# A hybrid decoder step on one core: the taps of a 31-wide depthwise convolution moved to column-grouped fp32 products

## The chip, the cores and the metric

One core of one Trainium2 chip runs the whole program. The metric is the device time of one execution in microseconds (us); less is better. Engines go by their names in the profile: PE (TensorE matmuls), PEld (its weight loads), DVE (VectorE), ACT (ScalarE), POOL (GpSimd), SP (SyncE, which issues most DMAs).

## The reference

Four layers over 512 prompt tokens and 8 x 4 sample tokens, each a mixer and a SwiGLU feed-forward net, all float32, width 1024. The mixers are gated linear attention (layers 0 and 3), forgetting attention (layer 1) and a convolution module (layer 2). Only the last is touched:

```python
def conv_module(x, buf, w1, b1, wdw, bdw, lng, lnb, w2, b2):
    u = x @ w1 + b1
    a, g = jnp.split(u, 2, axis=-1)
    u = a * jax.nn.sigmoid(g)
    ext = jnp.concatenate([buf.astype(u.dtype), u], axis=1)
    y = lax.conv_general_dilated(ext, wdw[:, None, :].astype(u.dtype), window_strides=(1,), padding='VALID',
                                 dimension_numbers=('NWC', 'WIO', 'NWC'), feature_group_count=D_MODEL) + bdw
    yf = y.astype(jnp.float32)
    mu = jnp.mean(yf, axis=-1, keepdims=True)
    ...
    out = jax.nn.silu(yf).astype(x.dtype) @ w2 + b2
    return out, ext[:, -(CONV_WIDTH - 1):, :]
```

The width is 31 taps; each channel has its own 31 weights, so y[t, c] is the sum over w of ext[t + w, c] * wdw[w, c].

## The kernel before, in words

Activations lie transposed: 1024 channels are 8 tiles of 128 partitions, 544 tokens (512 prompt, 32 sample) along the free axis. Every engine has a program of its own, written out in order; semaphores join them.

The convolution layer (`conv` of each engine) has these stages.

- **The projection w1.** 16 weight tiles of 128 x 1024 pass through a ring of four. For each, ACT rounds it to a high half (`high`, L2394), DVE subtracts to get the low half (`low`, L1632), PE multiplies (48 matmuls, L832 in `split_mm`). The halves have two slots, so a block's halves are made while the block before it is multiplied. The first four blocks belong to `stage_start`; twelve follow in `project_in`. After each pair of blocks DVE forms one channel tile of ext (`gates`, `inputs`, L2252 to L2271) in `ext_p`, 30 + 512 columns, and signals `conv_in`.
- **The taps.** Channel tiles 0 to 4 are done by DVE, one multiply-add of 128x512 per tap (L2284 the first, L2287 the other 30). `some_taps(6)` puts six of them behind each weight tile's `low`; the rest come after the sample tokens (L2309 to L2315). Channel tiles 5 to 7 are done by PE: for each tap a 128x128 diagonal matrix, written by ACT from the identity (L2824, 93 in all), times 512 shifted columns of `ext_p`, in fp32, 31 products added up in one PSUM bank (L1538). ACT copies the bank to `dw` (L2839).
- **The mean.** PE adds the eight tiles over the channels with a matrix of ones (`mean_sum`, L1546). In between it turns the last 30 rows, the new convolution state (L1559, L1565), which ACT copies and stores (L2848, L2853, L2649). Then follow centring, the deviation, silu, and the projection w2 (`project_out`).

```python
                todo = [(m, w) for m in DVE_TILES for w in range(CW)]
...
                for n in range(RING, 2 * KD):
                    low(n % RING, KD, s0 + n + 1)
                    if n >= 7 and n % 2 == 1:
                        gates((n - 3) // 2)
                        inputs((n - 3) // 2)
                    some_taps(6)
```

SP issues the loads in the order of its program: four of w1, the old state (L685), twelve more of w1, then w2 (L506 throughout), each after the ring slot is free.

Of the kernel before, what the change touches and what calls it, by code (L numbers as in the profile page):

```python
# [14 lines left out]
P = 128  # L15
RING = 4
# [32 lines left out]
def build(nc, T_in, T_out, depth=4):  # L49
# [38 lines left out]
    with ctx:  # L88
# [233 lines left out]
        st_new = part(0, KD * DB * CB).rearrange("p (k b w) -> p k b w", k=KD, b=DB)  # L322
        cs_rows = part(KD * DB * CB, 2 * D, SR).rearrange("p (r n) -> p r n", r=2)
        cp_rows = part(C0, D, CB)
# [5 lines left out]
        DVE_TILES, PE_TILES = (0, 1, 2, 3, 4), (5, 6, 7)  # L330

        def diag(m, w):

            if m == PE_TILES[0]:
                return part(C2 + w * P, P)
            home = yT if m == PE_TILES[1] else hT
            return home[:].rearrange("p k t -> p (k t)")[:, w * P:(w + 1) * P]
# [13 lines left out]
        ihi_done = sem("ihi_done")  # L351
# [17 lines left out]
        xsq_done = sem("xsq_done")  # L369
# [31 lines left out]
        conv_done = sem("conv_done")  # L401
        sample_done = sem("sample_done")
        diag_done = sem("diag_done")
# [95 lines left out]
        def _(sp):  # L499
# [179 lines left out]
            def conv():  # L679
                w1 = w_view(conv_w1[0])  # L680
                halves = (w1[:, :, 0:D], w1[:, :, D:2 * D])
                for n in range(2 * KD):
                    if n == RING:
                        sp.wait_ge(blk_done, t.blk)
                        sp.dma_start(st_rows, state_conv[0].rearrange("(r b) w n -> (b w) r n", r=2))\  # L685
                          .then_inc(rows_in, 16)
                    load(halves[n % 2], KD, 0, n // 2, n % RING, wlo_done, t.split + n + 1 - RING)
# [129 lines left out]
        def _(pe):  # L817
# [699 lines left out]
            def conv():  # L1517
                stage_start(i_hi)

                pe.wait_ge(rows_in, 16)  # L1520
# [9 lines left out]
                wait_banks()  # L1530

                for a, m in enumerate(PE_TILES):
                    bank = 2 + 2 * a
                    pe.wait_ge(conv_in, m + 1)
                    for w in range(CW):
                        if w % 8 == 0:
                            pe.wait_ge(diag_done, a * CW + min(w + 8, CW))
                        last = pe.matmul(acc[:, bank, :], diag(m, w), ext_p[:, m, w:w + SEQ],  # L1538
                                         start=(w == 0), stop=(w == CW - 1))
                    last.then_inc(acc_full[bank], 1)  # L1540
                    t.use(bank)

                def mean_sum(k, first, last):

                    for h in range(2):
                        ins = pe.matmul(acc[:, h, 0:HALF], ones[:], dw[:, k, h * HALF:(h + 1) * HALF], start=first, stop=last)  # L1546
                    return ins

                pe.wait_ge(sample_done, 1)
                for i, k in enumerate(DVE_TILES[:-1]):  # L1550
                    pe.wait_ge(conv_done, i + 1)
                    mean_sum(k, i == 0, False)
                for a, k in enumerate(PE_TILES):
                    pe.wait_ge(pe_taps, a + 1)
                    mean_sum(k, False, False)

                wait_banks((2, 4, 6))
                for k in range(KD):
                    last = pe.transpose(acc[0:CB, 2 + k // 4, (k % 4) * P:(k % 4 + 1) * P], ext_p[:, k, SEQ:EP], ident[:])  # L1559
                last.then_inc(acc_full[2], 1)  # L1560
                t.use(2)
                pe.wait_ge(packed, 1)
                for r in range(2):
                    for k in range(KD):
                        last = pe.transpose(acc[0:SR, 4 + 2 * r + k // 4, (k % 4) * P:(k % 4 + 1) * P],  # L1565
                                            st_new[:, k, r * HB:(r + 1) * HB, :].rearrange("p b w -> p (b w)"), ident[:])
                    last.then_inc(acc_full[4 + 2 * r], 1)
                    t.use(4 + 2 * r)

                pe.wait_ge(conv_done, len(DVE_TILES))  # L1570
                mean_sum(DVE_TILES[-1], False, True).then_inc(acc_full[0], 1)
# [44 lines left out]
        def _(dve):  # L1616
# [622 lines left out]
            def conv():  # L2239
                b0, s0 = t.blk, t.split  # L2240
                stage_start(2, 0, i_hi, (1, 3, hT))
                for k in range(KD):
                    t.use(2 * (k % 4))
                step(dve.memset(ext_p[:, :, 0:CB], 0.0))
# [32 lines left out]
                todo = [(m, w) for m in DVE_TILES for w in range(CW)]  # L2277

                def some_taps(n):

                    for m, w in todo[:n]:
                        dst, src = dw[:, m, 0:SEQ], ext_p[:, m, w:w + SEQ]
                        if w == 0:
                            ins = dve.tensor_scalar(dst, src, tap_scale(m, w), vcol("bdw", m), ALU.mult, ALU.add)  # L2284
                        else:
                            stepped()
                            ins = dve.scalar_tensor_tensor(out=dst, in0=src, scalar=tap_scale(m, w), in1=dst,  # L2287
                                                           op0=ALU.mult, op1=ALU.add)
                        if w < CW - 1:
                            step(ins)  # L2290
                        else:
                            ins.then_inc(conv_done, 1)
                    del todo[:n]

                for m in range(2):
                    gates(m)
                    inputs(m)
                for n in range(RING, 2 * KD):
# [4 lines left out]
                    some_taps(6)  # L2303
# [13 lines left out]
                some_taps(len(todo))  # L2317
                t.blocks(2 * KD, uses=KD // 2)
                for bank in (2, 4, 6):
                    t.use(bank)  # L2320

                t.use(0)
                dve.wait_ge(acc_out[0], t.out[0])
                for b in (2, 4, 6):
                    t.use(b)
# [51 lines left out]
        def _(act):  # L2377
# [422 lines left out]
            def conv():  # L2800
# [18 lines left out]
                diags = [(m, w) for m in PE_TILES for w in range(CW)]  # L2819

                def some_diags(n):

                    for m, w in diags[:n]:
                        act.activation(diag(m, w), ident[:], ACT.Copy, scale=tap_scale(m, w)).then_inc(diag_done, 1)  # L2824
                    del diags[:n]

                for n in range(RING, 2 * KD):
# [6 lines left out]
                some_diags(CW)  # L2834
                t.blocks(2 * KD, uses=KD // 2)
                for a, m in enumerate(PE_TILES):
                    bank = 2 + 2 * a
                    act.wait_ge(acc_full[bank], t.full[bank] + 1)
                    act.activation(dw[:, m, 0:SEQ], acc[:, bank, :], ACT.Identity, bias=vcol("bdw", m))\  # L2839
                       .then_inc(pe_taps, 1)  # L2840
                    act.wait_ge(pe_taps, a + 1)
                    act.nop().then_inc(acc_out[bank], 1)
                    t.use(bank)
# [3 lines left out]
                act.wait_ge(acc_full[2], t.full[2] + 1)  # L2847
                act.activation(cp_rows, acc[0:CB, 2:4, :].rearrange("p b n -> p (b n)"), ACT.Copy).then_inc(acc_out[2], 1)  # L2848
                t.use(2)
                for r in range(2):  # L2850
                    bank = 4 + 2 * r
# [4 lines left out]
                for b in (2, 4, 6):  # L2856
                    act.wait_ge(acc_out[b], t.out[b])
                store(cv_p[0, 0], cp_rows, nat_out)
                store(cv_s[0].rearrange("(r b) w n -> (b w) r n", r=2), cs_rows, nat_out)

# [17 lines left out]

                squares(0, range(KD))
# [6 lines left out]
                act.wait_ge(nat_out, 16 * (PT + 7))  # L2886
# [64 lines left out]
```

## Time and profile before

| | us |
|---|---|
| median of 3 runs | 3280.67 (3279.5 to 3286.32) |
| span of the profiled execution | 3283.3 |
| busy: PE | 3108.0 (95%) |
| busy: PEld | 2866.0 (87%) |
| busy: DVE | 1454.4 (44%) |
| busy: ACT | 1089.4 (33%) |
| busy: POOL | 174.6 (5%) |

The profile is of one execution, and the page gives its span, from the first to the last instruction. An engine's busy time is the union of its instructions' durations; matmuls are pipelined, so their durations overlap and what one costs is read from the distance of starts. An fp32 matmul leaves two records of each kind (62 for 31 products). "Idle before" in a row names who ended a wait.

### The profile page before, as it was taken

The page shows a single profiled execution, that of the slowest core. Times are in us where ns is not written, and L with a number is a line of the kernel's source. Part 1 is how long each engine was busy: PE and PEld are TensorE (multiplying, and loading weights), DVE is VectorE, ACT ScalarE, POOL GpSimd, SP SyncE. Part 2 cuts the span into 40 slices and gives each one's busy share as a digit, 9 for nine tenths or more (in the row PEclk, how much of TensorE's full clock was granted, in tenths as well). Part 3 has the DMA queues.
Part 4 walks back from the last instruction along what each step waited for, and adds up shares of the span by engine and source line. Part 5 has one row for each costly group of instructions (what it writes and reads, how often), then busy time and mean ns, then how long its engine had stood idle before and what let it go on. Part 6 is the DMA issues. An engine that isn't in the chain of part 4 may idle for free.

```text
span 3283.3 us, 63238 instructions
## 1 busy us (share of the span) xinstructions
PE 3108.0 (95%) x26547; PEld 2866.0 (87%) x26547; DVE 1454.4 (44%) x2121; ACT 1089.4 (33%) x1630; POOL 174.6 (5%) x274
## 2 busy tenths in 40 slices
PE   7998999999999999889999989899999999899998
PEld 7888999999966666689999884789999888899998
DVE  3546444333451211254442499664432454644422
ACT  3433222232275444442222341532222343322222
POOL 1001000014000000010000100010000100100001
PEclk9998999999989999899999999999999999999999
DMA  4133233323215999722333220222332213333331
GB/s 115 58 103 109 85 89 96 90 67 78 77 68 201 376 388 392 289 69 85 89 98 89 64 64 13 59 71 84 89 99 83 65 58 103 111 89 89 95 93 46
DMA packets 472464, 368.11 MB, mean 112 GB/s; under 512 B 24745, under 2 KB 436830, under 8 KB 472316
## 3 DMA queue, kind: packets, MB, share of 16 engines
q1 hardware_dynamic: 459248, 349.25, 33.1%
q10 hardware_dynamic: 11020, 16.22, 1.4%
q8 instruction: 111, 1.82, 0.2%
q0 software_dynamic: 2048, 0.53, 0.2%
q14 instruction: 37, 0.30, 0.0%
HBM read 348.68 MB, written 17.26 MB: 111 GB/s over the span
## 4 chain that ended last, share of the span: by engine, by line
PE 81%; DVE 11%; ACT 5%; issue 2%; POOL 2%; DMA 0%; SPq 0%; ACTq 0%; POOLq 0%; DVEq 0%
PE acc L832 62%; PE acc L1382 3%; DVE big L2287 3%; PE acc L1351 2%; PE acc L1423 2%; PE acc L864 2%; DVE h_lo L1680 1%; POOL xT L812 1%; ACT mix L2767 1%; DVE wsp L1632 1%; DVE yT L1648 1%; PE acc L943 1%; DVE big L1708 1%; PE acc L1366 1%; PE acc L1404 1%
## 5 line engine op out<-in xcount | busy, mean ns | idle before, releaser
L1632 DVE TENSOR_TENSOR wsp<-ring,wsp 128x1024 fp32r<-128x1024 f32 (+1 forms) x360 | 467.4, 1300 | 1098.9 <-ACT wsp L2394 1098.7
L832 PE MATMUL acc<-h_hi,wsp 128*128 128x272 f32 x5376 | 896.7, 289 | 3.2 <-ACT rstd L2451 3.2
L832 PE MATMUL acc<-h_lo,wsp 128*128 128x272 f32 x4320 | 897.3, 289 | 0.0
L2394 ACT ACTIVATE wsp<-ring 128x1024 fp32r<-128x1024 f32 (+1 forms) x360 | 401.8, 1117 | 1378.3 <-PE acc L832 1305.2
L832 PEld LDWEIGHTS acc<-h_hi,wsp 128*128 128x128 f32 x5376 | 758.0, 189 | 3.5 <-issue 3.5
L832 PEld LDWEIGHTS acc<-h_lo,wsp 128*128 128x128 f32 x4320 | 685.9, 190 | 0.0
L832 PE MATMUL acc<-i_hi,wsp 128*128 128x272 f32 x2560 | 439.6, 293 | 21.1 <-DVE wsp L1632 13.4
L832 PE MATMUL acc<-g_hi,wsp 128*128 128x272 f32 x2640 | 439.5, 288 | 0.0
L832 PEld LDWEIGHTS acc<-i_hi,wsp 128*128 128x128 f32 x2560 | 370.0, 193 | 24.5 <-issue 18.7
L832 PEld LDWEIGHTS acc<-g_hi,wsp 128*128 128x128 f32 x2640 | 371.7, 188 | 0.0
L832 PE MATMUL acc<-g_lo,wsp 128*128 128x272 f32 x1320 | 272.1, 288 | 0.0
L812 POOL TENSOR_TENSOR xT<-xT,yT 128x272 f32<-128x272 f32 x128 | 110.6, 898 | 2353.9 <-DVE yT L1648 2353.9
L832 PEld LDWEIGHTS acc<-g_lo,wsp 128*128 128x128 f32 x1320 | 207.4, 189 | 0.0
L2767 ACT ACTIVATE mix<-acc 128x1024 f32<-128x1024 f32 x128 | 129.2, 1022 | 124.8 <-PE acc L1382 124.8
L832 PE MATMUL acc<-o_hi,wsp 128*128 128x272 f32 x704 | 123.7, 295 | 11.6 <-DVE wsp L1632 7.7
L2066 DVE TENSOR_SCALAR yT<-acc,big 128x128 f32<-128x128 f32 x128 | 35.4, 344 | 222.4 <-PE acc L1404 124.8
L832 PEld LDWEIGHTS acc<-o_hi,wsp 128*128 128x128 f32 x704 | 102.6, 194 | 16.5 <-DVE wsp L1632 8.7
L2287 DVE SCALAR_TENSOR_TENSOR big<-big,vecs 128x512 f32<-128x512 f32 x150 | 112.8, 752 | 5.1
L2620 ACT ACTIVATE sil<-sil 128x544 f32<-128x544 f32 x88 | 57.9, 658 | 167.6 <-DVE sil L1967 167.5
L1382 PE MATMUL acc<-ident,mix 128*128 128x128 f32 x736 | 98.5, 279 | 4.1 <-POOL mix L797 4.0
L1382 PEld LDWEIGHTS acc<-ident,mix 128*128 128x128 f32 x736 | 78.9, 140 | 22.0 <-issue 16.1
L1351 PE MATMUL acc<-mix,big 128*32 128x128 f32 x2048 | 82.5, 279 | 10.8 <-ACT mix L2767 10.8
(407 smaller groups left out, 3242.0 us busy)
## 6 DMA issues: line engine op xcount, KB each, us to landing
ring<-in_ffn_w SPq DMA_DIRECT2D x176, 512.0 KB, 3.9
mix<-in_cache_fox_v SPq DMA_DIRECT2D x96, 512.0 KB, 9.3
mix<-in_cache_fox_k SPq DMA_DIRECT2D x92, 512.0 KB, 8.6
ring<-in_ffn_w SPq DMA_DIRECT2D x64, 704.0 KB, 4.4
big<-in_cache_fox_k SPq DMA_DIRECT2D x32, 512.0 KB, 7.9
big<-in_cache_fox_v SPq DMA_DIRECT2D x32, 512.0 KB, 12.8
ring<-in_conv_w SPq DMA_DIRECT2D x24, 512.0 KB, 3.9
ring<-in_gla_wr SPq DMA_DIRECT2D x16, 512.0 KB, 3.6
```

The costliest lines, as they stand in the source:

```text
L812: pool.tensor_tensor(xT[:, k, cols], xT[:, k, cols], yT[:, k, cols], ALU.add).then_inc(x_done, 1)
L832: last = pe.matmul(acc[:, bank + h, 0:HALF], wsp[:, s, w, k * P:(k + 1) * P], rhs[:, k0 + k, h * HALF:(h + 1) * HALF], start=start and k = ...
L864: last = pe.matmul(acc[:, 6 + h, 0:HALF], wsp[:, s, w, k * P:(k + 1) * P], rhs[:, k0 + k, HALVES[h]], start=start and k == 0 and w == 0 an ...
L1351: last = pe.matmul(acc[32 * j:32 * (j + 1), bank, out_cols], qz[:, j, q, :], rhs(2 * j + q), start=(q == 0), stop=(q == 1 and not more), s ...
L1382: last = pe.transpose(acc[:, bank + m // 4, (m % 4) * P:(m % 4 + 1) * P], keys[:, m * P:(m + 1) * P], ident[:])
L1423: last = pe.matmul(acc[32 * j:32 * (j + 1), 7, 0:256], ptb[:, u % 2, g * P + 32 * j:g * P + 32 * (j + 1)], page(places[s // 8], s % 8)[:, ...
L1632: dve.tensor_tensor(wsp[:, s, 1, 0:tiles * P], ring[:, slot, 0:tiles * P], wsp[:, s, 0, 0:tiles * P], ALU.subtract).then_inc(wlo_done, 1)
L2066: last = dve.tensor_scalar(z[:, g * PAGE:(g + 1) * PAGE], acc[:, 4 + n % 2, (g % 4) * PAGE:(g % 4 + 1) * PAGE], behind[:, ds(b * NPAGES + ...
L2287: ins = dve.scalar_tensor_tensor(out=dst, in0=src, scalar=tap_scale(m, w), in1=dst, op0=ALU.mult, op1=ALU.add)
L2394: act.activation(wsp[:, slot % SPLITS, 0, 0:tiles * P], ring[:, slot, 0:tiles * P], ACT.Copy)\
L2620: act.activation(sil[:, a, :], sil[:, a, :], ACT.Silu).then_inc(silu_made, 1)
L2767: act.activation(kT[:, g % 2].rearrange("p m k -> p (m k)"), acc[:, bank:bank + 2, :].rearrange("p b n -> p (b n)"), ACT.Copy).then_inc(kt ...
```

## The change

All eight channel tiles go to PE; DVE does no prompt taps, and ACT writes no diagonals.

For a product over four taps the 128 rows of the array are 4 taps by 32 channels: SP copies the 32 channels of a group g four times within SBUF, each copy one column further (`shifted(m)`, 4 shifts x 4 groups = 16 DMAs of 32 partitions x 539 columns for a tile, 128 in all). The weights are 128 x 32: in row (s, c) and column c the weight of tap 4q + s of channel c, else zero. DVE writes them for a whole tile in one 128x1024 product (`tap_columns`: a folded identity times the tap weights, both broadcast); eight of these replace 155 multiply-adds. The tap weights come in eight small DMAs (`tap_rows`), two transposes on PE and one ACT copy (`taps_gs`). PE then does 8 tap groups x 4 channel groups = 32 fp32 products per tile, each 32 columns of the array wide, with 512 moving columns; the four channel groups of a tile write the four quarters of one bank. The 32nd tap's weight is zero (the last group begins at tap 27 and its first row block is cleared).

PE's order becomes: taps of tiles 0 to 6, the turned state rows, taps of tile 7, then all eight mean sums. The new state rows lie in `hT` and `sil`, so ACT now waits for their stores before it squares (`nat_out`).

```diff
+                def shifts(m):
+                    sp.wait_ge(conv_in, m + 1)
+                    for s in range(TG):
+                        for g in range(CG):
+                            sp.dma_start(shifted(m)[32 * s:32 * (s + 1), g, 0:ZW],
+                                         ext_p[32 * g:32 * (g + 1), m, s:s + ZW]).then_inc(shift_in[m % 4], 16)
-                load_out(w_view(conv_w2[0]))
+                shifts(0)
+                shifts(1)
+                sp.wait_ge(blk_done, t.blk)
+                shifts(2)
+                shifts(3)
+                wo = w_view(conv_w2[0])
+                for m in range(RING):
+                    load(wo, KD, 0, m, m, blk_done, t.blk + m + 1 - RING)
+                for m in range(4, KD):
+                    sp.wait_ge(taps_used, m - 3)
+                    shifts(m)
...
-                for a, m in enumerate(PE_TILES):
-                    bank = 2 + 2 * a
-                    pe.wait_ge(conv_in, m + 1)
-                    for w in range(CW):
-                        if w % 8 == 0:
-                            pe.wait_ge(diag_done, a * CW + min(w + 8, CW))
-                        last = pe.matmul(acc[:, bank, :], diag(m, w), ext_p[:, m, w:w + SEQ],
-                                         start=(w == 0), stop=(w == CW - 1))
+                def taps(m):
+                    pe.wait_ge(acc_out[m // 2 * 2], t.out[m // 2 * 2])
+                    pe.wait_ge(taps_made, m + 1)
+                    pe.wait_ge(shift_in[m % 4], 16 * TG * CG * (m // 4 + 1))
+                    for q in range(NG):
+                        for g in range(CG):
+                            last = pe.matmul(acc[32 * g:32 * (g + 1), m, :],
+                                             tap_tile(m)[:, (q * CG + g) * 32:(q * CG + g + 1) * 32],
+                                             shifted(m)[:, g, tap_at(q):tap_at(q) + SEQ], start=(q == 0),
+                                             stop=(q == NG - 1), skip_group_check=True, tile_position=(0, 32 * g))
+                    last.then_inc(taps_used, 1)
...
+                def tap_columns(m):
+                    dve.tensor_tensor(tap_tile(m).rearrange("p (q g c) -> p q g c", q=NG, g=CG),
+                                      fold.rearrange("p (q g c) -> p q g c", q=1, g=1).to_broadcast([P, NG, CG, 32]),
+                                      taps_gs[:, :, CG * m:CG * (m + 1)].rearrange("p q (g c) -> p q g c", c=1)
+                                      .to_broadcast([P, NG, CG, 32]), ALU.mult).then_inc(taps_made, 1)
...
                 for n in range(RING, 2 * KD):
                     low(n % RING, KD, s0 + n + 1)
...
-                    some_taps(6)
+                    if n - RING < KD - 1:
+                        tap_columns(n - RING)
...
-                    some_diags(min(8, len(diags) - CW))
...
+                act.wait_ge(nat_out, 16 * (PT + 7))
                 squares(0, range(KD))
```

How the instructions stand, SP first: its issues in the convolution layer, before. `in_conv_w` are weight tiles of w1 and then w2.

```order
L506 DMA ring<-in_conv_w 128x8x128 [waits wlo_done] x4
L685 DMA mix<-in_state_conv 120x2x1024 [waits blk_done]
L506 DMA ring<-in_conv_w 128x8x128 [waits wlo_done] x12
L506 DMA ring<-in_conv_w 128x8x128 [waits blk_done] x4
L506 DMA ring<-in_conv_w 128x8x128 [waits wlo_done] x4
```

The same place on SP in the changed kernel (`mix<-big 32x539` is a shifted copy):

```order
L706 DMA mix<-in_state_conv 120x2x1024 [waits blk_done]
L709 DMA mix<-in_conv_wdw 32x4x32 x8
L527 DMA ring<-in_conv_w 128x8x128 [waits wlo_done] x12
L722 DMA mix<-big 32x539 [waits conv_in]
L722 DMA mix<-big 32x539 x15
...
L722 DMA mix<-big 32x539 [waits conv_in,blk_done]
L722 DMA mix<-big 32x539 x15
...
L527 DMA ring<-in_conv_w 128x8x128 [waits blk_done] x4
L722 DMA mix<-big 32x539 [waits conv_in,taps_used]
...
L527 DMA ring<-in_conv_w 128x8x128 [waits wlo_done] x4
```

Two tiles of copies are queued behind the last w1 load, two wait for the end of the projection, then the first four w2 tiles, and four tiles of copies that each wait for an earlier tile's taps.

PE from the end of the projection to the mean, before:

```order
L1538 MATMUL acc<-big,mix 128x512 [waits acc_out6,acc_out4,acc_out7,acc_out3,conv_in,acc_out2,diag_done,acc_out1,acc_out0]
...
L1538 MATMUL acc<-big,hT 128x512 x6
L1546 MATMUL acc<-big,ones 128x272 [waits conv_done,sample_done]
...
L1546 MATMUL acc<-big,ones 128x272 [waits pe_taps]
...
L1559 MATMUL acc<-ident,big 30x128 [waits acc_out6,acc_out4,acc_out2]
L1565 MATMUL acc<-ident,mix 120x128 [waits packed]
L1565 MATMUL acc<-ident,mix 120x128 x15
L1546 MATMUL acc<-big,ones 128x272 [waits conv_done]
```

and in the changed kernel:

```order
L1592 MATMUL acc<-mix,yT 32x512 [waits shift_in0,taps_made,acc_out0]
L1592 MATMUL acc<-mix,yT 32x512 x31
...
L1592 MATMUL acc<-mix,big 32x512 [waits shift_in2,taps_made,acc_out6]
L1592 MATMUL acc<-mix,big 32x512 x31
L1609 MATMUL acc<-ident,big 30x128 [waits pe_taps]
...
L1614 MATMUL acc<-ident,hT 120x128 x15
L1592 MATMUL acc<-mix,yT 32x512 [waits shift_in3,taps_made,acc_out6]
L1592 MATMUL acc<-mix,yT 32x512 x31
L1602 MATMUL acc<-big,ones 128x272 [waits pe_taps,acc_out0,sample_done]
```

No wait for DVE's taps (`conv_done`) or ACT's diagonals (`diag_done`) is left; waits for the copies (`shift_in`) and for the weights (`taps_made`) stand at each tile's head, and the mean sums stand behind the last taps.

## Rows read from the trace of the kernel before

**Rows 1.** Windows: us, busy (count) of PE, PEld, DVE, ACT, POOL, clock, DMA share, GB/s.

```profile
1024.00:1354.00 330.00, 312.01 (x5287) 227.34 (x5285) 62.70 (x187) 161.02 (x177) 9.41 (x21) 1.00 0.98 382
1895.10:1975.70 80.60, 75.56 (x576) 74.71 (x576) 76.80 (x113) 31.52 (x73) 0.00 (x0) 0.97 0.25 72
1975.70:2059.80 84.10, 81.58 (x186) 35.86 (x187) 80.83 (x101) 11.18 (x34) 0.00 (x0) 0.98 0.02 7
```

**Rows 2.** PE waits, 1895.2 to 1978.3: who for whom, us, times, longest.

```profile
PE acc L832 <- DVE wsp L1632: 8.0, 4, 3.0
PE acc L1538 <- ACT hT L2824: 2.5, 1, 2.5
```

**Rows 3.** DVE, timeline 1911 to 1926: start, us, engine, line, operation.

```profile
1910.95 1.23 DVE L1632 TENSOR_TENSOR wsp<-ring,wsp 128x1024 fp32r<-128x1024 f32 x1
1912.10 0.72 DVE L2252 TENSOR_TENSOR sil<-acc,rstd 128x544 f32<-128x544 f32 x1
...
1914.91 4.69 DVE L2287 SCALAR_TENSOR_TENSOR big<-big,vecs 128x512 f32<-128x512 f32 x6
1919.52 1.22 DVE L1632 TENSOR_TENSOR wsp<-ring,wsp 128x1024 fp32r<-128x1024 f32 x1
...
1925.26 1.22 DVE L1632 TENSOR_TENSOR wsp<-ring,wsp 128x1024 fp32r<-128x1024 f32 x1
```

**Rows 4.** Chain that ended last, 1976 to 2073, shares by line.

```profile
by line: DVE big L2287 63.5%; DVE mix L2309 15.6%; DVE big L2313 9.9%; issue 3.5%; DVE big L2315 2.0%; PE acc L1546 1.2%; DVE big L2284 1.0%; DVE big L2269 0.8%; DVE sil L2252 0.7%; ACT root L2862 0.7%; DVE big L2333 0.5%; DVE big L2260 0.5
```

**Rows 5.** PE, timeline 1975 to 2082.

```profile
1975.28 0.41 PE L832 MATMUL acc<-i_hi,wsp 128*128 128x272 f32 x2
1978.22 28.55 PE L1538 MATMUL acc<-big,mix 128*128 128x512 f32 x62 [2.53 <-ACT hT L2824]
2006.61 26.78 PE L1538 MATMUL acc<-big,yT 128*128 128x512 f32 x62
2033.22 26.78 PE L1538 MATMUL acc<-big,hT 128*128 128x512 f32 x62
2059.84 6.58 PE L1546 MATMUL acc<-big,ones 128*128 128x272 f32 x28
2066.26 1.04 PE L1559 MATMUL acc<-ident,big 128*30 128x128 f32 x8
2067.13 1.91 PE L1565 MATMUL acc<-ident,mix 128*120 128x128 f32 x16
2070.48 1.18 PE L1546 MATMUL acc<-big,ones 128*128 128x272 f32 x4 [1.44 <-DVE big L2287]
```

**Rows 6.** Chain, 2100 to 2140: five weight tiles of w2.

```profile
2108.07 30.34 PE acc L832 x240
```

**Rows 7.** PE, timeline 1157 to 1170, sample attention, column-grouped fp32.

```profile
1159.25 1.93 PE L1423 MATMUL acc<-mix,sil 128*32 128x256 f32 x32
...
1164.15 3.66 PE L1423 MATMUL acc<-mix,sil 128*32 128x256 f32 x64
```

**Rows 8.** DVE, the line of the sample windows: ns min/median/max.

```profile
L2309 DVE TENSOR_TENSOR mix<-big,vecs x8: 1950/1958/1967, 1978.8 to 2002.4; 128x992 f32<-128x992 f32 x8
```

**Rows 9.** SP, timeline of small DMA issues back to back, three stretches.

```profile
673.87 2.88 SPq L620 DMA_DIRECT2D fbias<-in_fox_bf  x2
...
676.79 2.73 SPq L620 DMA_DIRECT2D fbias<-in_fox_bf  x6
...
802.48 7.76 SPq L632 DMA_DIRECT2D yT<-in_cache_fox_logf  x15
```

**Rows 10.** DMA issues: count, KB each, us to landing.

```profile
out_cv_s<-mix ACTq DMA_DIRECT2D x1, 960.0 KB, 5.9
...
out_y_sample<-big ACTq DMA_DIRECT2D x1, 128.0 KB, 2.0
```

**Rows 11.** ACT, timeline 2060 to 2072.5.

```profile
2060.04 0.69 ACT L2839 ACTIVATE big<-acc,vecs 128x512 f32<-128x512 f32 x1 [25.93 <-PE acc L1538]
...
2068.25 1.90 ACT L2853 ACTIVATE mix<-acc 120x1024 f32<-120x1024 f32 x2
```

More of the change, by code:

```diff
@@ L368, in build @@
         sum_done = sem("sum_done")
-        xsq_done = sem("xsq_done")
         sq_done = sem("sq_done")
@@ L400, in build @@
         packed = sem("packed")
-        conv_done = sem("conv_done")
         sample_done = sem("sample_done")
-        diag_done = sem("diag_done")
+        taps_made = sem("taps_made")
+        shift_in = [sem(f"shift_in{i}") for i in range(4)]
+        taps_used = sem("taps_used")
         conv_in = sem("conv_in")
@@ L686, in conv @@
                           .then_inc(rows_in, 16)
+                        for q in range(NG):
+                            sp.dma_start(tap_rows[32 * (q % 4):32 * (q % 4 + 1), q // 4, :]
+                                         .rearrange("u (s c) -> u s c", c=32),
+                                         conv_wdw[0, tap_at(q):tap_at(q) + TG].rearrange("s (u c) -> u s c", c=32))\
+                              .then_inc(rows_in, 16)
                     load(halves[n % 2], KD, 0, n // 2, n % RING, wlo_done, t.split + n + 1 - RING)
@@ L689, in conv @@
                 t.split += 2 * KD
-                load_out(w_view(conv_w2[0]))
+                def shifts(m):
[15 more added lines that the diff above has]
+                    shifts(m)
+                for m in range(RING, KD):
+                    load(wo, KD, 0, m, m % RING, wlo_done, t.split + m + 1 - RING)
+                t.blocks(KD)
+                t.split += KD
             for i in range(depth):
@@ L1543, in mean_sum @@
-                def mean_sum(k, first, last):
-                    for h in range(2):
[L1546 to L1555, printed above, removed]
@@ L1557, in conv @@
-                wait_banks((2, 4, 6))
+                pe.wait_ge(acc_out[0], t.out[0])
+                for i in range(2):
+                    last = pe.transpose(acc[:, 0, i * P:(i + 1) * P], tap_rows[:, i, :], ident[:])
+                last.then_inc(acc_full[0], 1)
+                t.use(0)
+                project_in(2 * KD - RING)
+                def taps(m):
+                    pe.wait_ge(acc_out[m // 2 * 2], t.out[m // 2 * 2])
+                    pe.wait_ge(taps_made, m + 1)
+                    pe.wait_ge(shift_in[m % 4], 16 * TG * CG * (m // 4 + 1))
+                    for q in range(NG):
+                        for g in range(CG):
[4 more added lines that the diff above has]
+                    last.then_inc(taps_used, 1)
@@ L1558, in conv, with mean_sum @@
+                def mean_sum(k):
+                    pe.wait_ge(pe_taps, k + 1)
+                    for h in range(2):
+                        last = pe.matmul(acc[:, h, 0:HALF], ones[:], dw[:, k, HALVES[h]], start=k == 0, stop=k == KD - 1)
+                    return last
+                for m in range(KD - 1):
+                    taps(m)
+                pe.wait_ge(pe_taps, 6)
                 for k in range(KD):
-                    last = pe.transpose(acc[0:CB, 2 + k // 4, (k % 4) * P:(k % 4 + 1) * P], ext_p[:, k, SEQ:EP], ident[:])
@@ L1560, in conv @@
-                last.then_inc(acc_full[2], 1)
-                t.use(2)
+                    last = pe.transpose(acc[0:CB, k // 4, (k % 4) * P:(k % 4 + 1) * P], ext_p[:, k, SEQ:EP], ident[:])
+                last.then_inc(acc_full[0], 1)
                 pe.wait_ge(packed, 1)
@@ L1564, in conv @@
                     for k in range(KD):
-                        last = pe.transpose(acc[0:SR, 4 + 2 * r + k // 4, (k % 4) * P:(k % 4 + 1) * P],
+                        last = pe.transpose(acc[0:SR, 2 + 2 * r + k // 4, (k % 4) * P:(k % 4 + 1) * P],
                                             st_new[:, k, r * HB:(r + 1) * HB, :].rearrange("p b w -> p (b w)"), ident[:])
[L1567 to L1571, printed above, removed]
+                    last.then_inc(acc_full[2 + 2 * r], 1)
+                for bank in (0, 2, 4):
+                    t.use(bank)
+                taps(KD - 1)
+                pe.wait_ge(sample_done, 1)
+                pe.wait_ge(acc_out[0], t.out[0])
+                for k in range(KD):
+                    last = mean_sum(k)
+                last.then_inc(acc_full[0], 1)
                 t.use(0)
@@ L2243, in conv @@
                     t.use(2 * (k % 4))
+                t.use(0)
+                turned = t.out[0] + 1
+                step(dve.tensor_reduce(fold, ident[:].rearrange("p (r c) -> p c r", c=32), AX.X, ALU.add))
                 step(dve.memset(ext_p[:, :, 0:CB], 0.0))
@@ L2297, in conv @@
                     inputs(m)
+                dve.wait_ge(acc_out[0], turned)
+                step(dve.memset(taps_gs[0:32, NG - 1, :], 0.0))
+                stepped()
                 for n in range(RING, 2 * KD):
@@ L2316, in conv @@
                 last.then_inc(sample_done, 1)
-                some_taps(len(todo))
+                dve.wait_ge(taps_used, 1)
+                tap_columns(KD - 1)
                 t.blocks(2 * KD, uses=KD // 2)
-                for bank in (2, 4, 6):
+                for bank in (0, 2, 4):
                     t.use(bank)
@@ L2323, in conv @@
                 dve.wait_ge(acc_out[0], t.out[0])
-                for b in (2, 4, 6):
-                    t.use(b)
                 t.sq += 2 * KD
@@ L2818, in conv @@
                     t.use(bank)
[L2819 to L2825, printed above, removed]
+                act.wait_ge(acc_full[0], t.full[0] + 1)
+                act.activation(taps_gs.rearrange("p q u -> p (q u)"), acc[:, 0, 0:2 * P], ACT.Copy)\
+                   .then_inc(acc_out[0], 1)
+                t.use(0)
                 for n in range(RING, 2 * KD):
@@ L2855, in conv @@
                     t.use(bank)
-                for b in (2, 4, 6):
+                for b in (0, 2, 4):
                     act.wait_ge(acc_out[b], t.out[b])
```

81 lines of the change are left out of this document (38 added, 43 removed).

## Prediction

> **What bounds the kernel now.** Read the windows first, to see who is busy in the convolution layer. While w1 is multiplied and while the taps run, PE and DVE are both over 90% busy [rows 1], so busy time alone doesn't tell who paces. The waits do: PE stood still for DVE's `low` four times, 8.0 us in all; the longest, 3.0, is the stage's first block and stays, which leaves 5.0 [rows 2]. The reason is in DVE's timeline: a pair of weight tiles takes 14.31 us (1910.95 to 1925.26), of which two runs of six taps are 9.4 [rows 3]. PE needs 12.14 for two tiles, from 30.34 for five where nothing holds it [rows 6].
>
> From 1976 to 2073 the chain runs almost wholly through DVE: its multiply-adds (L2287) are 63.5% of it, the sample windows most of the rest [rows 4]. PE's taps end at 2059.84 and DVE's last tile is summed only at 2070.48, after a wait of 1.44 [rows 5]. So PE's three tiles and DVE's five end 10 us apart, both behind a PE idle of 2.53 us at the start, for ACT's last diagonals [rows 2, 5]. The stretch that counts goes from the last w1 product, 1975.69, to the end of the last mean sum, 2071.66: **95.97 us** [rows 5].
>
> **The price of the new products.** One full fp32 product over 512 columns costs 26.61 / 31 = 0.858 us (2006.61 to 2033.22) [rows 5]. The change has 8 x 8 x 4 = 256 of them; one after another they would take 220 us. Whether four narrow ones share the array can be read in this trace: the sample attention already issues fp32 products 32 columns wide, four at a time, over 256 columns. A run of 32 records (16 products, four groups) lasts 1.93 us and one of 64 lasts 3.66, so 16 more cost 1.73 and a group of four 0.4325 [rows 7]. That is what one full product over 256 columns would cost (0.858 / 2 = 0.429): the four run side by side. For 512 columns I take 0.865 per group, bounds 0.858 and 3.43 (no overlap). A tile is 8 groups, 6.92 us; eight tiles are **55.4**. The clock was granted in full through that attention [rows 1], so I put no cold time on them; the first diagonal tile took 28.39 against 26.61 after its wait [rows 5], and PE now doesn't wait there.
>
> **The new stretch on PE.** Taps 55.4; the 24 transposes that stay, 2.6 (0.87 for 8, by that 0.109 each) [rows 5]; the mean sums, now all behind the taps, 32 records at 6.42 / 28 = 0.229, **7.3** [rows 5]. Before, all but the last tile's sums lay beside DVE's taps; that is a loss, and it is in the sum. For the joints (switches of tile width, waits already met) 0.4, bounds 0 and 1. Together 65.7, against 95.97: **30.3 us less**.
>
> **The projection.** 72 of DVE's taps (six behind each of twelve weight tiles) and 62 of ACT's diagonals go. In their place DVE writes seven weight tiles (`tap_columns`, 128x1024). Such a broadcast product isn't in the trace; the nearest rows are 1.22 for `low` [rows 3] and 1.96 for the sample windows over 992 elements [rows 8]. I take the dearer, as it too reads broadcast operands. A pair is then 2 x 1.22 + 2.81 (gates and inputs, 1912.10 to 1914.91) [rows 3] + 2 x 1.96 = 9.2, under PE's 12.14. PE paces, and **5.0 us** go. Ahead of the fifth block stand two more transposes, a memset and an ACT copy of 128x256 in front of `high`; by ACT's 0.69 for 128x512 [rows 11] I take 0.4, bounds 0 and 0.7. The fold of the identity on DVE runs while PE still multiplies the first blocks: nothing.
>
> **The copies.** 128 more DMAs on SP, and the only new thing PE can wait for. The trace has no copy within SBUF. Issues with fixed addresses: six of `fbias` in 2.73, so 0.46 each; with a page number to fetch, 15 in 7.76, about 0.53; the first two of `fbias` took 1.44 each [rows 9]. Landing: 2.0 us for 128 KB on 32 partitions [rows 10]; a copy is 69 KB. I take 0.46, so 7.4 us of issuing per tile, and 2.0 to land. Tiles 0 and 1 are issued behind the last w1 load, some four blocks (24 us) before the projection ends. Counted from its end, tiles 2 and 3 are there at 9.4 and 16.8; the four w2 loads queued next cost 1.7; tiles 4 to 7 are there at 25.9, 33.3, 40.7 and 48.1. PE wants tiles 2 to 6 at 13.8, 20.8, 27.7, 34.6, 41.5, and tile 7, behind the transposes, at 51.0. None is late; the margin at tile 6 is 0.8, so a stall begins when an issue costs over about 0.5. The w2 tiles come later than now by some 15 us and aren't wanted until the deviation is done. The eight loads of tap weights cost SP 3.7 us near 1846, long before their use.
>
> **Off the path.** ACT copies eight banks at 0.69 [rows 11], each beside the next tile's taps; the last lies beside the first seven tiles' sums (6.4). DVE's sample windows, eight started 3.37 apart [rows 8] behind the last gates (2.8), end some 30 us after the projection, under taps that take 55. ACT's earlier wait for the stored state: transposes done at 51.0, copies (1.0 and 1.9) [rows 11] and issue until 55, landing 5.9 [rows 10], so 61 against 65.7 for the mean. It is met by 5; without that cover it would cost what is missing.
>
> **The sum.** 30.3 + 5.0 - 0.4 = 34.9. Against the profiled span of 3283.3 that is 3248.4; the median of the runs lies 2.6 lower, so I predict **3245.8 us**.
>
> **The rivals.**
> - *The copies pace PE* (20%). For: a margin of 0.8 us, and no row shows a copy within SBUF. Against: 0.46 for the same kind of issue. At 0.56 an issue (9.0 a tile) tile 6 lands at 48.7, 7.2 late, and tile 7 is then no longer late: 3253.0. Up to 0.75 (12 a tile) the last taps end at 6 x 12 + 3.7 + 6.9 = 82.6 instead of 57.9: 3270.5. The Trainium skill ("SBUF — State Buffer", section "Door 1: The DMA port swizzle") says that 32 partitions reach only half of the SBUF ports, 189 GB/s for 1 MiB. By it a tile of 1.1 MB takes an estimated 5.8 us, still under the issuing; if reading paid the same again, 11.7, and my sum would be 3268.7. No run here shows it.
> - *Groups overlap only partly* (6%). If each pass waited for the one before to drain, it would cost its whole record, 0.61 (26.78 less 61 starts of 0.429) [rows 5], instead of 0.429: 1.22 a group, 78.1 for all, 22.7 more: 3268.5. The attention's runs speak against it [rows 7], though with half the columns. The Trainium skill ("TensorE: Matmul & The Clock Gate", "Part 3: Packing small matmuls") gives three column tiles over 512 columns a gain of 2.38, not 3. At that ratio four would take an estimated 1.08 a group and the time would be 3259.7. The trace disagrees so far, with 0.4325 for four against 0.429 for one.
> - *Slower: the issue queue* (4%). If each copy costs 1.44 us, as the first two of `fbias` did [rows 9], a tile takes 23.0, the last taps end at 148.6 and the mean at 155.9, which is 90.2 more than forecast: 3336. The point from which it decides: 34.9 us of gain are used up when 6 tiles take 57.9 + 34.9 - 10.6 = 82.2, 13.7 a tile or 0.86 an issue. For: an unknown kind of DMA. Against: six of eight in that row took 0.46.
> - *No change* (3%): the copies at just that rate, or PE idling so often that half clock eats the gain.
>
> **How the numbers follow.** A measurement of this kernel tells about 0.2% (6.6 us) from no change. The forecast has 67%, its own range 3239 to 3252: clock levels differ by some 2.5 us from stage to stage (0.97 and 0.98 granted [rows 1]), and the joints, the start and a late tile 6 give the rest. The range 3238 to 3268 takes in most of the first rival and borders on the partial overlap. Faster: 67 + 20 + 6 = 93%; same 3%; slower 4%.
>
> **What would show it.** In the changed profile: the L1592 products of a tile start 6.9 us apart, with no idle before them put down to a DMA; w1 blocks 6.07 apart, no wait for `low` after the first; SP's copies 0.46 apart; the mean ready about 66 us after the last w1 product; DVE's 150 multiply-adds gone from the chain, PE's taps in their place. Idle before L1592 from `shift_in` would be the first rival; 8 to 10 us a tile without idle the second. A mean that comes over 100 us after the projection proves the forecast wrong altogether.

## The result, and the profile after

In five runs beside five of the kernel before, the changed kernel took 3266.98 us (median; 3263.0 to 3269.31) against 3284.94 (3279.5 to 3293.83). The ratio is 0.9945, 95% interval 0.9934 to 0.9956: faster by some 18 us, half of the 35 us that were forecast. The profiled execution has a span of 3261.4 us, 21.9 less than before's 3283.3.

First the same windows as [rows 1], cut where the stages end now (w1's blocks with VectorE's correction, then taps and mean):

```profile
1024.00:1354.00 330.00, 308.77 (x5261) 224.49 (x5252) 64.27 (x186) 159.24 (x175) 9.38 (x21) 1.00 0.98 384
1890.50:1962.90 72.40, 72.39 (x580) 72.25 (x581) 33.43 (x48) 14.36 (x15) 0.00 (x0) 1.00 0.33 89
1962.90:2048.60 85.70, 67.65 (x569) 26.49 (x568) 30.47 (x31) 10.80 (x13) 0.00 (x0) 0.96 0.48 116
```

In w1's stretch PE is busy throughout, and DVE, which was busy for 76.80 of 80.60 us, for 33.43 of 72.40. In the second stretch DVE is no longer the limit either (30.47), but PE works for only 67.65 of 85.70 us. What it waited for from 1890 to 2050 (answers to [rows 2]):

```profile
PE acc L1592 <- DMA mix<-big: 18.1, 5, 8.8
PE acc L881 <- DVE wsp L1685: 3.0, 1, 3.0
```

The three further waits for `low` are gone; five waits for the shifted copies have come. The timeline of PE shows where (answers to [rows 5]; a tile's taps are 64 records, an x192 is three tiles):

```profile
1962.87 20.81 PE L1592 MATMUL acc<-mix,yT 128*32 128x512 f32 x192
1986.61 7.07 PE L1592 MATMUL acc<-mix,yT 128*32 128x512 f32 x64 [2.93 <-DMA mix<-big]
2002.45 8.36 PE L1592 MATMUL acc<-mix 128*32 128x512 f32 x64 [8.77 <-DMA mix<-big]
2013.23 7.07 PE L1592 MATMUL acc<-mix 128*32 128x512 f32 x64 [2.42 <-DMA mix<-big]
2023.35 7.08 PE L1592 MATMUL acc<-mix,big 128*32 128x512 f32 x64 [3.05 <-DMA mix<-big]
...
2034.03 7.08 PE L1592 MATMUL acc<-mix,yT 128*32 128x512 f32 x64 [0.88 <-DMA mix<-big]
2041.04 7.60 PE L1602 MATMUL acc<-big,ones 128*128 128x272 f32 x32
```

Tiles 0 to 2 run through; every tile from 3 to 7 waits. After the wait of 8.77 tile 4 takes 8.36 instead of 7.07, since TensorE's clock was granted at half (0.50) from 1998.4, when PE had stood still for 4.7 us, to 2005.1:

```profile
1998.40:2005.10 6.70, 2.65 (x16) 0.79 (x20) 0.00 (x0) 0.00 (x0) 0.00 (x0) 0.50 0.49 113
```

That cost nothing in the end, since tiles 5 to 7 waited for their copies behind it. On SP's queue in the same time:

```profile
1929.72 55.29 SPq L722 DMA_DIRECT2D mix<-big  x64
1985.06 4.57 SPq L527 DMA_DIRECT2D ring<-in_conv_w  x4
1989.73 42.73 SPq L722 DMA_DIRECT2D mix<-big  x64
```

and for line 722 (the copies) the duration of an issue in ns, min/median/max, and the time from an issue to its landing, when the data are there:

```profile
L722 SPq DMA_DIRECT2D mix<-big x128: 508/591/1683, 1929.7 to 2031.9; - x128
...
DMA to landing us min/median/max: 2.0/2.1/5.4
```

The copies of tiles 4 to 7 were issued without a pause, 64 in 42.73 us: 0.67 each, 10.7 a tile, against PE's 6.9. Once issued they mostly landed in 2.1.

Where the 21.9 us of the two profiled executions lie: w1's stretch 80.6 to 72.4, 8.2; from the last w1 product to the end of the mean 95.97 to 85.7 (1962.94 to 2048.64), 10.3; the part ahead of w1 was 4.6 shorter in this execution; the part behind the mean 1.1 longer. The part ahead is the same code but for what stands in front of the fifth block, which took 0.25 more (from the turning of the old state 4.83, 1885.69 to 1890.52, against 4.58), forecast 0.4; in the runs below, with that code unchanged, it ends anywhere from 1889.7 to 1896.4, so its 4.6 is scatter. The part behind the mean was longer in every run, by 0.8 at least; why stays open. So 18.5 lie where the change is, and the medians differ by 18.0.

### The profile page after: what moved, and what is told of

It reads as the page before. It is cut to its first block, busy times and chain, and to the rows that moved or that the text cites. A ratio compares the mean times of both kernels' runs of the same rounds, so it can differ in the third digit from the quotient of the medians.

```text
span 3261.4 us, 63803 instructions
## 1 busy us (share of the span) xinstructions
PE 3076.5 (94%) x26875; PEld 2842.8 (87%) x26875; DVE 1351.0 (41%) x1976; ACT 1065.5 (33%) x1543; POOL 173.7 (5%) x274
## 3 DMA queue, kind: packets, MB, share of 16 engines
q0 software_dynamic: 2048, 0.53, 0.2%
## 4 chain that ended last, share of the span: by engine, by line
PE 84%; DVE 6%; ACT 5%; SPq 2%; POOL 2%; issue 1%; DMA 0%; ACTq 0%; POOLq 0%; DVEq 0%
PE acc L881 64%; PE acc L1431 3%; PE acc L1400 2%; SPq L722 2%; PE acc L1472 2%; PE acc L913 2%; DVE h_lo L1733 1%; POOL xT L861 1%; ACT mix L2814 1%; DVE yT L1701 1%; PE acc L992 1%; DVE big L1761 1%; PE acc L1415 1%; PE acc L1453 1%; DVE wsp L1685 1%
## 5 line engine op out<-in xcount | busy, mean ns | idle before, releaser
L881 PE MATMUL acc<-h_lo,wsp 128*128 128x272 f32 x4320 | 895.3, 289 | 0.0
L881 PEld LDWEIGHTS acc<-i_hi,wsp 128*128 128x128 f32 x2560 | 368.5, 192 | 18.5 <-issue 13.0
L936 PE MATMUL acc<-h_lo,wsp 128*128 128x272 f32 x256 | 81.9, 320 | 0.0
```

The lines of the kernel that those rows point to most:

```text
L881: last = pe.matmul(acc[:, bank + h, 0:HALF], wsp[:, s, w, k * P:(k + 1) * P], rhs[:, k0 + k, h * HALF:(h + 1) * HALF], start=start and k = ...
L936: last = pe.matmul(acc[:, 2 * j + h, 0:HALF], wsp[:, j, w, k * P:(k + 1) * P], rhs[:, k, HALVES[h]], start=k == 0 and w == 0 and rhs is hi ...
```

## The experiments

Two theories. **T1**: SyncE's issuing of the copies paces the taps, at a price for each issue. **T2**: their transfer does. Times are medians; ratios are against runs of the kernel before on the same chip, and are estimated from all runs, so they need not be the quotient of two medians. The medians scatter by several us, so beside each stands the **stretch**, from the last w1 product to the end of the mean in the profiled execution (before 95.97, forecast 65.7, changed 85.7). In the runs below it is counted from the start of the first tap product, 0.07 ahead of that product's end; counted so, the change has 85.8.

**No copies.** SP issues none, and PE reads the input tile unshifted.

```
-   pe.wait_ge(shift_in[m % 4], 16 * TG * CG * (m // 4 + 1))
+   pe.wait_ge(conv_in, m + 1)
-   ... shifted(m)[:, g, tap_at(q):tap_at(q) + SEQ] ...
+   ... ext_p[:, m, tap_at(q):tap_at(q) + SEQ] ...
```

> All 128 copies of the shifted channels are left out, and the tap products read the unshifted input instead, so the tap sums are not those of the convolution (the count and shape of the products are the same). Both theories (T1: SyncE's rate of issuing copies, 0.63 us each, paces the taps; T2: the copies' own transfer paces them) say that the five waits for copies (18.1 us) and the half clock after the longest of them (1.3 us) go: 3267.0 - 19.4 = 3247.6 us, and the stretch from the last projection product to the end of the mean sums 66 us instead of 85.7. If something else lies right under the copies (ScalarE's evacuation of a tile, VectorE's tap tiles), less than half of it goes: above 3257.

3248.06 us, ratio 0.9905 (0.9888 to 0.9922). PE's timeline has no wait left in the stretch:

```profile
1967.06 27.68 PE L1584 MATMUL acc<-big,yT 128*32 128x512 f32 x256
1994.56 13.91 PE L1584 MATMUL acc<-big,mix 128*32 128x512 f32 x128
...
2025.00 7.60 PE L1594 MATMUL acc<-big,ones 128*128 128x272 f32 x32
```

From 1967.06 to 2032.60 it is 65.54 us. The copies cost the changed kernel 20.2 us, and nothing else lies under them.

**Two queues.** From tile 2 on, half of the 16 copies of a tile is issued by ScalarE; bytes, rows and slots stay.

```
-   for g in range(CG):                          # SyncE
+   for g in range(CG if m < 2 else CG // 2):
+   for g in range(CG // 2, CG):                 # ScalarE, m >= 2
+       act.dma_start(shifted(m)[32 * s:32 * (s + 1), g, 0:ZW], ...)
```

> From tile 2 on half of each tile's 16 copies is issued by ScalarE, which has nothing but one evacuation a tile to do there; bytes and transfers are the same. T1 (SyncE's issuing paces): each engine issues 8 a tile, 5.1 us, under TensorE's 7.0 a tile, and the waits go: 3267.0 - 19.4 = 3247.6, within 4. T2 (the transfers themselves pace): nothing changes, 3267, within 4, and issue to landing grows beyond 2.0 us as both queues wait for the same path.

3251.65 us, ratio 0.9901 (0.9886 to 0.9916); stretch 74.6. Four of the five waits are gone, so T1 holds; one, for tile 4, was not expected (and behind it half clock: 15.88 for two tiles that take 13.92):

```profile
2003.37 15.88 PE L1592 MATMUL acc<-mix 128*32 128x512 f32 x128 [6.94 <-DMA mix<-big]
```

The DMA issues from 1980 to 2004 (count, KB each, us to landing) tell why:

```profile
mix<-big ACTq DMA_DIRECT2D x35, 67.4 KB, 5.8
ring<-in_conv_w SPq DMA_DIRECT2D x4, 512.0 KB, 9.5
mix<-big SPq DMA_DIRECT2D x25, 67.4 KB, 5.7
```

With two issuers the four weight loads ahead of tile 4's copies meet them in the DMA engines, which moved 238 GB/s in that time, and a copy lands after 5.7 us instead of 2.1. Of SP's eight copies for tile 4 (1985.0 to 1993.2) the last landed only after 10.2, at 2003.23, and PE started at 2003.37:

```profile
DMA to landing us min/median/max: 5.7/6.5/10.2
```

The place in the queue alone would not have done it: issued behind the loads from 1985.25, eight copies at 0.63 and a landing of 2.1 are there at 1992.4, an estimate from the change's rows, and PE asked for tile 4 at 1996.43. So T2 is wrong for the changed kernel and right for one tile of this one.

**Weights last.** One queue as in the change; the four loads of w2 go behind all copies.

```
+   for m in range(4, KD): sp.wait_ge(taps_used, m - 3); shifts(m)
    for m in range(RING): load(wo, KD, 0, m, m, blk_done, ...)
-   for m in range(4, KD): sp.wait_ge(taps_used, m - 3); shifts(m)
```

> The four first loads of the output projection's weights are moved from between the copies of tile 3 and tile 4 to behind all copies. T1: SyncE is behind from tile 2 to tile 7, so everything after it comes earlier by the 4.6 us that these four took to issue: the wait for tile 4 falls from 8.8 to about 4.2 us, the others stay, 3267.0 - 4.6 - about 1 for the clock = 3261.5. T2: the loads (2 MB) hold the copies up by the bytes that they move, about as much or more, 3259 to 3263; this run prices the position, it does not tell the theories apart. If the weights now come late for the output projection, the gain is given back there.

3260.43 us, ratio 0.9932 (0.9919 to 0.9946); stretch 79.9, 5.9 less than in the change. Waits in it, and four of its tiles:

```profile
PE acc L1592 <- DMA mix<-big: 8.8, 4, 3.8
```

```profile
1992.47 8.71 PE L1592 MATMUL acc<-mix,yT 128*32 128x512 f32 x64 [2.19 <-DMA mix<-big]
2002.82 7.07 PE L1592 MATMUL acc<-mix 128*32 128x512 f32 x64 [1.64 <-DMA mix<-big]
2013.68 10.04 PE L1592 MATMUL acc<-mix 128*32 128x512 f32 x64 [3.79 <-DMA mix<-big]
...
2034.74 7.08 PE L1592 MATMUL acc<-mix,yT 128*32 128x512 f32 x64 [1.15 <-DMA mix<-big]
```

The waits fell by 9.3 us, more than the 4.6 expected. But half clock now took 4.6 instead of 1.3: 8.71 and 10.04 for tiles that take 7.07. Since PE still waited 1.15 for tile 7's copies behind them, the copies set the end here as in the change, and the slower tiles only stand where PE would have waited. What the place of the loads was worth is the 5.9: their 4.67 on the queue (1985.06 to 1989.73), and 1.1 by which the first copy behind them was held (1.68 instead of 0.59). Waits of 2 to 4 us were enough for half clock here, while in the change the tiles behind 2.42 and 3.05 ran at 7.07. The profiled execution is the slowest of the five (3267.93). The weights did not come late: behind the mean PE waits as in the change.

**Copies of two tiles.** The same bytes in half as many issues. The copies of a pair wait until both tiles are formed and both slots are free.

```
-   sp.dma_start(shifted(m)[32*s:32*(s+1), g, 0:ZW], ext_p[32*g:32*(g+1), m, s:s+ZW])
+   sp.dma_start(pair[32*s:32*(s+1), :, g*(ZW+1):g*(ZW+1)+ZW], ext_p[32*g:32*(g+1), m:m+2, s:s+ZW])
```

> Each copy takes two channel tiles at once (32 partitions, two rows of 2156 bytes each): the same bytes, half as many issues (64), and a pair's copies start only when both of its slots are free. T1 with a cost per issue: 8 issues a tile, 5.1 us, the waits go, 3247.6, within 4. T1 with a cost per row or per byte of an issue: an issue takes about 1.2 us, still 10 a tile, and the pairs start later: 3267 to 3275. T2: a copy lands after about 4 us instead of 2 and a tile still takes 10: 3267 to 3275. The first is told from the other two by the time, these two by the spacing of the issues.

3254.4 us, ratio 0.9917 (0.9904 to 0.9931); stretch 74.7. The spacing decides between the two forms of T1. SP's queue, 17 issues of the change without a disturbance, then 10 of this kernel:

```profile
1967.75 10.74 SPq L722 DMA_DIRECT2D mix<-big  x17
```

```profile
1990.59 6.38 SPq L724 DMA_DIRECT2D mix<-big  x10
```

(10.74 - 0.59) / 16 = 0.634 and (6.38 - 0.60) / 9 = 0.642: an issue of twice the bytes and rows costs the same. The price is one for each issue. The time expected for that, 3247.6, was missed by a wait of 0.60 for tile 2, and by one that is again tile 4's behind the weight loads, with half clock after it (16.09 for 13.92):

```profile
1996.56 16.09 PE L1592 MATMUL acc<-mix 128*32 128x512 f32 x128 [6.01 <-DMA mix<-big]
```

**Two queues and weights last.** Both edits together.

> Two queues for the copies from tile 2 on, and the four weight loads behind them. In the run with two queues alone one wait was left, 6.9 us for tile 4: its copies landed 5.6 us after their issue because the 2 MB of weights filled the DMA engines (9 tenths busy at 200 to 300 GB/s). If that is right the wait goes with the loads, and no other comes: 3248 us, within 4, the stretch from the last projection product to the end of the mean sums 66 to 67 us. If two queues of copies fill the DMA engines by themselves (about 210 GB/s where both issue, so 16 x 67.4 KB / 210 = 5.1 us a tile, an estimate from that run), they still stay under TensorE's 7.0 a tile. A rival (it is the SBUF to SBUF path, not the weights) has 5 us or more of waits left at tile 4: 3253 or more.

3249.16 us, ratio 0.9892 (0.9876 to 0.9909); stretch 65.54. No wait for a copy is left:

```profile
1966.91 27.68 PE L1592 MATMUL acc<-mix,yT 128*32 128x512 f32 x256
1994.40 13.92 PE L1592 MATMUL acc<-mix 128*32 128x512 f32 x128
2008.14 7.05 PE L1592 MATMUL acc<-mix,big 128*32 128x512 f32 x64
...
2024.85 7.60 PE L1602 MATMUL acc<-big,ones 128*128 128x272 f32 x32
```

Line 722's copies (SP) landed after a median of 2.1 us, and with the loads out of their way the two queues moved 190 GB/s at a DMA share of 0.77 (1981 to 1999), and 214 in a stretch in which no issue was held up:

```profile
1981.00:1999.00 18.00, 18.00 (x172) 5.51 (x168) 17.24 (x16) 3.79 (x4) 0.00 (x0) 1.00 0.77 190
1972.00:1982.00 10.00, 10.00 (x100) 3.03 (x96) 9.79 (x10) 0.69 (x1) 0.00 (x0) 1.00 0.81 214
```

**Through HBM.** Each tile is stored once and loaded back by four copies, one for each shift; weights last.

```
+   sp.dma_start(ext_rows[m], ext_p[:, m, :]).then_inc(rows_in, 16)
+   sp.wait_ge(rows_in, 16 * (NG + m + 2))
    for s in range(TG):
-       for g in range(CG): sp.dma_start(shifted(m)[32*s:32*(s+1), g, 0:ZW], ext_p[32*g:32*(g+1), m, s:s+ZW])
+       sp.dma_start(shifted(m)[32*s:32*(s+1), :, 0:ZW],
+                    ext_rows[m, :, s:s+ZW].rearrange("(g c) t -> c g t", g=CG))
```

> Each finished tile is stored once to a scratch tensor in HBM, and loaded back by 4 copies, one for each shift, which fill all four groups of 32 channels at once: 5 issues a tile instead of 16, with a wait for the store to land between; the four weight loads are last. T1 (cost per issue): about 5 x 0.63 = 3.2 us of issuing and 2 to 2.5 us of landing between, under 6 us a tile; the waits go, 3248, within 4. Rival (the way through HBM is slower): store and load take over 7 us a tile and the waits are back, above 3255.

3245.27 us, ratio 0.9875 (0.9858 to 0.9891); stretch 65.54. One tile on SP's queue:

```profile
1991.62 1.74 SPq L728 DMA_DIRECT2D mix<-ext_rows  x4
1993.41 0.43 SPq L721 DMA_DIRECT2D ext_rows<-big  x1
1999.36 1.74 SPq L728 DMA_DIRECT2D mix<-ext_rows  x4
```

The round is 7.7 us, not under 6: a store landed only after 6.0 us (median; 2 to 2.5 expected), a load after 4.6. That is longer than PE's 6.9 a tile, but the slots are filled up to four tiles ahead, and no wait came of it. The issues are cheaper, too: four in 1.74 us, (1.74 - 0.43) / 3 = 0.44, for 269.5 KB each.

**Rows of 512 columns.** To see whether the length of 2156 bytes makes the price.

```
-   shifted(m)[32*s:32*(s+1), g, 0:ZW],  ext_p[32*g:32*(g+1), m, s:s+ZW]
+   shifted(m)[32*s:32*(s+1), g, 0:SEQ], ext_p[32*g:32*(g+1), m, s:s+SEQ]
-   shifted(m)[:, g, tap_at(q):tap_at(q) + SEQ]    # PE
+   shifted(m)[:, g, 0:SEQ]
```

> As the changed kernel, but each copy takes 512 instead of 539 columns (rows of 2048 bytes instead of 2156), and the products read columns 0 to 511 of them for every group of taps: 27 columns of each copy are left out, and the tap sums are not those of the convolution. If an issue's 0.63 us is a cost of the instruction whatever its rows, its spacing stays 0.63 and the time 3267. If it comes from rows that are no multiple of 512 bytes, the spacing falls to that of the weight loads, 0.37 to 0.4, 6 us a tile, and most of the waits go: 3250 to 3256.

One run: 3271.61 us, four waits of 16.7 us together. SP's queue has the same 17 issues in the same time:

```profile
1973.53 10.73 SPq L722 DMA_DIRECT2D mix<-big  x17
```

The length of the rows has no part in it.

**Pairs and weights last.** One queue, 64 copies, the loads behind them.

> Copies of two tiles at once (64 issues instead of 128, same bytes, one queue) and the four weight loads behind them. With pairs alone a wait of 0.6 us and one of 6.0 us, for tile 4 behind the weight loads, were left. If those loads made the second, it goes: 3248 to 3249, with at most 1 us of waits. If it came from the pairs' later start (both slots must be free), it stays at 3 us or more: 3252 or more.

3245.96 us, ratio 0.9881 (0.9864 to 0.9899); stretch 65.54, without a wait:

```profile
1966.82 27.68 PE L1592 MATMUL acc<-mix,yT 128*32 128x512 f32 x256
1994.32 13.92 PE L1592 MATMUL acc<-mix 128*32 128x512 f32 x128
...
2024.76 7.60 PE L1602 MATMUL acc<-big,ones 128*128 128x272 f32 x32
```

So the waits that pairs alone had left came from the loads and not from the later start. This kernel and the one through HBM beat both the kernel before, by 1.2%, and, by the ratios, the change, by 0.6 to 0.7%. Their intervals overlap, with that of two queues and weights last too, and all three have the same stretch: between them the runs don't decide.

## Why the prediction was half right

**The step that failed** is a term of the copies: "I take 0.46, so 7.4 us of issuing per tile, and 2.0 to land", and with it "None is late". A copy within SBUF cost SP 0.634 in an undisturbed row, and single issues took 0.6 to 1.1 us longer, which made 0.67 on the mean; the four weight loads in the middle of the queue took 4.57 instead of 1.7. Seen from the end of the projection, tiles 3 to 7 could start at 23.7, 39.5, 50.3, 60.4 and 71.1 us (1986.61 less 1962.94, and so on); forecast were landings at 16.8, 25.9, 33.3, 40.7 and 48.1. The prediction gave 0.8 us of margin at tile 6 and put the point at which the stall begins at about 0.5 us an issue. By its own terms it is nearer: 80 issues stand ahead of that tile, so 0.8 is 0.01 an issue, and the stall begins at 0.47. Even its dearer row, 0.53 [rows 9], would have made tile 6 late by 4.6. The price was taken from loads out of HBM [rows 9], the cheap end of two unlike rows, and for loads out of HBM it holds: the eight of the tap weights, onto 32 partitions like the copies, took 3.69, forecast 3.7, and those in the run through HBM 0.44 each.

```profile
1841.88 3.69 SPq L709 DMA_DIRECT2D mix<-in_conv_wdw  x8
```

What it didn't hold for is a copy with both ends in SBUF; why that is dearer is not shown. Landing was right (2.0 forecast, 2.1 measured), so T2 had no part in the change's loss.

**What happened is the first rival**, with a chance of 20%. Its own line carries further than its text: 3253.0 at 0.56 and 3270.5 at 0.75 give 3263.1 at 0.67, and 2.9 more for the slower weight loads make 3266.0, against 3266.98 measured. That the two are 1 us apart is partly luck, since two things that the line leaves out nearly cancel: the kernel before ran at 3284.94 here, 4.3 above the 3280.67 that the forecast counts from, and the projection gave 3.2 more than forecast. The stretch is the better test: 65.7 + 17.3 + 2.9 = 85.9, against 85.7.

**Every term of PE's sum held.** Without waits the stretch is 65.54 in four runs, forecast 65.7. Four tiles in 27.68 and two in 13.92 make (27.68 - 13.92) / 2 = 6.88 a tile or 0.860 a group of four, forecast 0.865: the groups share the array in full over 512 columns as they did over 256. The mean sums took 7.60 for 7.3. The Trainium skill ("TensorE: Matmul & The Clock Gate", "Part 3: Packing small matmuls") would have had about 1.08 a group by its ratio of 2.38 for three tiles, an estimate; this trace disagrees, with 0.860.

**The projection** came out 8.2 us shorter, not 5.0. All waits for `low` behind the first went, as forecast, and `tap_columns` cost 1.22 on DVE, the cheaper of the two bounds:

```profile
1910.01 1.23 DVE L1685 TENSOR_TENSOR wsp<-ring,wsp 128x1024 fp32r<-128x1024 f32 x1 [0.83 <-ACT wsp L2441]
1911.16 1.22 DVE L2335 TENSOR_TENSOR mix<-big,yT 128x1024 f32<-128x1024 f32 x1
...
1916.03 1.23 DVE L1685 TENSOR_TENSOR wsp<-ring,wsp 128x1024 fp32r<-128x1024 f32 x1 [3.65 <-ACT wsp L2441]
```

Most of the other 3.2 is the clock: the stretch was granted 0.97 before [rows 1] and 1.00 now. Before, the loss lies in its first 10 us:

```profile
1895.10:1905.10 10.00, 9.99 (x61) 10.00 (x62) 9.64 (x14) 5.34 (x14) 0.00 (x0) 0.73 0.37 107
1905.10:1915.10 10.00, 10.00 (x82) 10.00 (x81) 9.38 (x16) 5.46 (x16) 0.00 (x0) 1.00 0.35 99
```

That is 2.7 us behind the first block's wait of 3.0, which all kernels here have. The run with the weights last had it as well (74.9 us at 0.96), the others not (72.4). What decides is not shown; it isn't a gain of the change that can be counted on.

**Off the path** the forecast was right: neither ACT's evacuations nor DVE's sample windows nor the stored state made PE wait in any run, and the weights of w2 could come later still.

**The other rivals** didn't occur. Of the copies' path the prediction cited the Trainium skill ("SBUF — State Buffer", "Door 1: The DMA port swizzle"): 32 partitions reach half of the ports, and 1 MiB moves at 189 GB/s, from which it estimated 5.8 us a tile. The trace does not show 189 as a limit for these copies: from two queues they ran at 214 GB/s without being held up, and landed after 2.1 us as before, so issuing limited them still. The prediction's own addition, 11.7 us a tile if reading pays again, is not so here: pairs, 8 issues of 0.64 a tile, were issued in 5.1 us a tile, and PE didn't wait. Pairs came nearest to a limit of the transfer: in the run with pairs and weights last 16 of them in a row moved 208 GB/s, and the time to landing grew from 2.5 us (the first two) to 3.5 (the last six):

```profile
1968.00:1978.00 10.00, 10.00 (x96) 2.98 (x92) 9.68 (x12) 3.04 (x3) 0.00 (x0) 1.00 0.89 208
DMA to landing us min/median/max: 2.5/2.5/2.6
DMA to landing us min/median/max: 3.4/3.5/3.6
```

## What to carry to other kernels

When a change brings many small DMAs, price the queue that issues them: count times the spacing of the same kind of copy, against what the consumer takes for as much work; divide the margin by the number of issues ahead of it (0.8 us over 80 issues was 0.01 each), and where no row shows that kind, a margin of a few per cent isn't a margin. The cure is fewer issues (wider copies, one copy for several groups) or a second idle issuer, and no large load in the middle of a queue that something waits for. Removing one limit uncovers the next: with issuing halved, the same weight loads delayed the copies by their transfer instead of by their place.

## What the runs showed of the hardware that was not expected

- A copy from SBUF to SBUF cost its issuer 0.63 to 0.64 us, with rows of 2048 or 2156 bytes, 67 or 135 KB alike, and from ScalarE as from SyncE (in the run with two queues ScalarE issued eight in 5.07). In the run through HBM loads of 270 KB into the same slots cost 0.44.
- Five of the change's 128 copies took 0.6 to 1.1 us longer than their neighbours. One is the first behind the weight loads. The other four (1966.06, 1979.79, 2006.65, 2026.23) begin within 0.3 us of the start of a 16 KB packet on the queue that the profile's DMA table calls `instruction` (1965.80, 1979.67, 2006.49, 2026.10); here is the first, in the view of DMA from 1965.5 to 1966.5 (packets, MB, share of the 16 engines). In the run with the weights last all four long copies do the same. It is a coincidence in time; no run moved these packets.

```profile
q8 instruction: 1, 0.02, 9.6%
```

- Four loads of 512 KB in a row took 4.2 to 7.1 us to issue although their slots were free. Why stays open; no run was made for it.
- Beside 2 MB of weight loads, a 67 KB copy landed after 5.7 us instead of 2.1.
- A store of 271 KB to HBM landed after 6.0 us, where 128 KB on 32 partitions took 2.0 [rows 10].
- After waits of 2 to 4 us PE's clock fell to half for part of the next tile in some executions (7.07 became 8.71 and 10.04) and not in others.
